# Bare rows at the opening, pairwise layer norm sums and the first tap of mixer A on ScalarE, in a two-layer hybrid decoder step on eight cores

## The chip, the cores and the metric

The kernel runs on the 8 cores of one Trainium2 chip. Each core works on its own sequence of the prompt and its own 16 of the 128 sample sequences; the cores don't talk to each other. The metric is the device time of the slowest core, in microseconds (us), as the median of several runs.

## The reference, cut to what matters

Layer 0 is the one that the change touches. In the reference:

```python
hn = x * rsqrt(mean(x*x) + EPS) * g                      # RMSNorm over 1024 features
a_bg, a_cg, a_x, a_z, b_val, b_gate, b_z = split(hn @ w_in)   # seven parts, 512 columns each
conv_a = causal width-3 depthwise conv of (a_cg * a_x)
y_a = a_bg * conv_a * silu(a_z)
glu = b_val * sigmoid(b_gate)
conv_b = causal width-31 depthwise conv of glu + bias
y_b = silu(layernorm(conv_b)) * silu(b_z)                # mean and variance over 512 features
h = x + concat(y_a, y_b) @ w_out
h = h + (p @ w_ple) * sigmoid(h @ w_pg)                  # then layer 1: pooling mixer, same shape
```

Layer 1 has the pooling mixer in the place of mixers A and B; a final RMSNorm follows. Per core there are 2048 prompt tokens and 128 sample tokens. The outputs are h after the final norm and the last rows of each mixer's inputs.

## The kernel before, in words

**Units.** The tokens of a core are five units: units 0 to 3 are 512 prompt tokens each, unit S (4) is the 128 sample tokens. Features lie on the 128 partitions in chunks, so x of a unit is 8 chunks of 128x512 (`h`, f32). Activations for TensorE are bf16 in `rows` (two sets: `hn` for normed rows, `yc` for the mixers' results). Phase 0 takes units 0 and 1 through both layers, phase 1 takes units 2, 3 and S.

**Weights.** They come in 41 pieces of 128x2048 (1 MB in DRAM, f32, turned into 512 KB of bf16 by POOL's software DMA), each of two chunks, through a ring of eight buffers; both phases load all 41. A piece is loaded when the last matmul that used its buffer eight pieces ago is done; the first few wait as written in `gpsimd_program`: piece 0 for the first x load, piece 1 and later for x12 (unit 1's third load).

**Loads of x.** Unit 0 and 1 have four loads of 512 KB each (`load_x`; x12 is unit 1, load 2): loads 0 and 2 of each unit on SP's queue, 1 and 3 on ScalarE's. Units 2 and 3 load once for the norm (into `wide`, `early`) and again as the residual: `again(2)` and `again(3)`, 2 MB on SP's queue, each after the store that empties `h`.

**Order of work.** Nothing is scheduled at run time. `build_plan` walks through the steps of TensorE, with a clock `p.now` in which a chunk of eight matmuls is 8, and `tensor` gives each following operation of ScalarE, VectorE and SP a due time after its matmuls. Each engine's list is then sorted by due time and executed in order, with semaphore waits in between. `staggered` interleaves the units: in phase 0, unit 1 comes `LAG0` steps behind unit 0; in phase 1, units 3 and S come 5 steps behind unit 2. `extra` puts further items at a step.

**Opening of layer 0.** For unit 0: squares (half on ScalarE, half on VectorE as `dsquare`), eight ones-matmuls `sum_` that add them over the partitions, `root` on ScalarE (Ln, Exp of -0.5, with table loads), eight `scale` on VectorE that write `hn`, then `opening`: TensorE goes through the eight k with v and g of chunk 0 side by side, so that each row is used as it comes. Unit 1 has the same at `LAG0` with v, g and z. Banks: a ring of six for products, two for sums; `take` waits until the operation that empties the bank is done.

**Mixers.** For each of four chunks j: `glu_` on VectorE from `th` (tanh on ScalarE) and the v bank, `shift` on SP (four DMAs of shifted copies into `Z`, a ring of three), `conv` on TensorE as 32 small matmuls (needs `wconv`, made by `wc`), then `xb` and `sqb` on ScalarE (value and square of conv plus bias); `xbb` casts to bf16, and `lnsum` adds both over partitions with 4 + 4 matmuls. Mixer A: `cgs`, `cx`, taps `a0`, `a1`, `a2` on VectorE, `ya0`, `ya`.

## Time and profile before

| | |
|---|---|
| median of 3 runs | 714.54 us (714.44 to 714.72) |
| the profiled execution, its own time | 713.57 us |
| its span, slowest core (core 3) | 712.0 us (all cores 708.8 to 712.0) |
| TensorE / VectorE / ScalarE busy | 673.0 / 434.8 / 330.6 us |
| mean granted TensorE clock | 0.993 |
| matmuls recorded | 4080 |

The span is from the first to the last instruction of a core; the run's time is a little longer. The time of the profiled execution differs from the median by the spread between runs. Engines work side by side, so busy times don't add up to the span.

### The profile page before, as it was taken

To read this page: it belongs to the slowest core of one execution; us is meant where nothing else is said; L and a number is where in the kernel's file an instruction comes from. 1 tells how busy PE (TensorE), PEld (TensorE's weight loads), DVE (VectorE), ACT (ScalarE), POOL (GpSimd) and SP (SyncE) were. 2 spreads that over 40 slices of the span, in tenths; PEclk is the share of its full clock that TensorE was granted. 3 is DMA by queue.
4 is the path that set the end of the run, shared out by engine and by line. 5 is a ranking of instruction groups with operands and counts; after the bars stand their busy time and mean duration, and the time that the engine had idled before them with its cause. 6 is when DMAs were issued, how large, how long until landed. Compare 5 with 4: busy or idle time off the path is not lost.

```text
span 712.0 us, 14321 instructions; the slowest of 8 cores (708.8 to 712.0 us)
## 1 busy us (share of the span) xinstructions
PE 673.0 (95%) x4080; PEld 322.1 (45%) x4080; DVE 434.8 (61%) x821; ACT 330.6 (46%) x582; POOL 49.7 (7%) x97
## 2 busy tenths in 40 slices
PE   0799999999999999999999999899999999999992
PEld 0334444444444444444445445455544455555540
DVE  1473139865677776487753246794567757855676
ACT  2533326553565323758623324454566533235573
POOL 0100001001010011100000001000101001010000
PEclk9999999999999999999999999999999999999997
DMA  8989699447072566965987899954604356371005
GB/s 217 165 161 185 102 172 159 79 62 111 12 112 42 83 89 159 160 156 77 237 141 181 163 227 163 175 77 83 110 12 89 60 113 129 90 120 31 2 30 240
DMA packets 32697, 85.05 MB, mean 119 GB/s; under 512 B 4832, under 2 KB 17632, under 8 KB 31200
## 3 DMA queue, kind: packets, MB, share of 16 engines
q0 software_dynamic: 13392, 45.85, 42.5%
q1 hardware_dynamic: 17216, 27.13, 14.9%
...
## 4 chain that ended last, share of the span: by engine, by line
PE 82%; DMA 7%; DVE 4%; issue 3%; ACT 1%; SPq 1%; DVEq 1%; POOL 0%; ACTq 0%; POOLq 0%
PE bank L514 26%; PE bank L597 17%; PE bank L606 15%; PE bank L622 7%; PE bank L551 4%; PE bank L612 4%; PE bank L523 3%; DMA h<-xp 3%; PE bank L585 2%; PE bank L645 2%; DMA wring<-wts 2%; DMA Z<-glu 1%; SPq L1107 1%; DMA Z<-glu_s 1%; PE bank L632 1%
## 5 line engine op out<-in xcount | busy, mean ns | idle before, releaser
L514 PE MATMUL bank<-rows,wring 128*128 128x512 bf16 (+1 forms) x1256 | 238.5, 346 | 3.5 <-DVE glu L883 1.6
L514 PEld LDWEIGHTS bank<-rows,wring 128*128 128x128 bf16 x1256 | 111.4, 98 | 125.0 <-issue 9.8
L606 PE MATMUL bank<-rows,wring 128*128 128x512 bf16 (+1 forms) x640 | 130.5, 347 | 0.0
L597 PE MATMUL bank<-rows,wring 128*128 128x512 bf16 (+1 forms) x640 | 120.6, 347 | 0.1
L606 PEld LDWEIGHTS bank<-rows,wring 128*128 128x128 bf16 x640 | 58.3, 98 | 62.8
L1072 POOL DMA_DIRECT2D wring<-wts x82 | 43.5, 532 | 595.6 <-PE bank L514 216.1
L966 DVE TENSOR_TENSOR h<-bank,h 128x512 f32<-128x512 f32 (+1 forms) x80 | 47.7, 610 | 57.6 <-PE bank L597 57.1
L597 PEld LDWEIGHTS bank<-rows,wring 128*128 128x128 bf16 x640 | 56.6, 98 | 57.0 <-issue 0.7
L676 ACT ACTIVATE stat<-h 128x512 bf16<-128x512 f32 (+1 forms) x100 | 53.9, 549 | 40.6 <-DVE h L978 35.5
L758 ACT ACTIVATE rows<-h 128x512 bf16<-128x512 f32 (+1 forms) x80 | 43.4, 562 | 59.4 <-DVE h L966 58.5
L972 DVE SCALAR_TENSOR_TENSOR at<-at,bank 128x512 f32<-128x512 f32 (+1 forms) x80 | 48.4, 605 | 28.1 <-ACT at L763 28.1
L763 ACT ACTIVATE at<-bank 128x512 f32<-128x512 f32 (+1 forms) x80 | 41.5, 525 | 32.7 <-PE bank L606 17.7
L978 DVE SCALAR_TENSOR_TENSOR h<-at,h 128x512 f32<-128x512 f32 (+1 forms) x80 | 48.9, 611 | 12.1 <-DVE at L972 11.9
L622 PE MATMUL bank<-rows,wring 128*128 128x512 bf16 (+1 forms) x288 | 54.8, 343 | 0.1
L840 DVE SCALAR_TENSOR_TENSOR rows<-h,pars,rt 128x512 bf16<-128x512 f32 (+1 forms) x64 | 38.3, 645 | 12.6 <-ACT rt L693 10.9
L585 PE MATMUL bank<-stat,onesb 128*128 128x512 bf16 (+1 forms) x120 | 26.7, 363 | 17.7 <-ACT stat L676 10.4
L612 PE MATMUL bank<-pT,wring 128*128 128x512 bf16 (+1 forms) x160 | 42.5, 347 | 0.0
L776 ACT ACTIVATE wide<-bank 128x512 f32<-128x512 f32 x32 | 18.8, 594 | 45.6 <-PE bank L622 24.8
L622 PEld LDWEIGHTS bank<-rows,wring 128*128 128x128 bf16 x288 | 25.7, 98 | 27.1 <-issue 0.2
L782 ACT ACTIVATE rows<-bank 128x512 bf16<-128x512 f32 (+1 forms) x40 | 20.3, 532 | 29.8 <-PE bank L514 29.7
L551 PE MATMUL bank<-Z,wconv 128*32 128x512 bf16 (+1 forms) x640 | 32.1, 349 | 2.1 <-DMA Z<-glu 2.1
L700 ACT ACTIVATE at<-bank 128x512 f32<-128x512 f32 (+1 forms) x20 | 10.2, 531 | 41.9 <-PE bank L514 33.8
...
## 6 DMA issues: line engine op xcount, KB each, us to landing
wring<-wts POOLq DMA_DIRECT2D x82, 512.0 KB, 7.0
...
h<-xp SPq DMA_DIRECT2D x4, 512.0 KB, 11.6
```

The costliest lines, as they stand in the source:

```text
L514: mm = pe.matmul(b[:, 0:T(t)], lhsT=wt(t, chunk, k), rhs=src[:, k, 0:T(t)], start=(k == 0), stop=(k == 7))
L551: mm = pe.matmul(flat(t, b[32 * q:32 * q + 32, 0:T(t)]), lhsT=wconv[:, j, m, q, :], rhs=tap(t, zt[:, q, :], 0, 4 * m, 38), start=(m == 0), ...
L597: mm = pe.matmul(b[:, 0:T(t)], lhsT=wt(t, chunk, k), rhs=yc(t)[:, k, 0:T(t)], start=(k == 0), stop=(k == 7))
L606: mm = pe.matmul(b[:, 0:T(t)], lhsT=wt(t, (f"gate{l}", oc), k), rhs=hb(t)[:, k, 0:T(t)], start=(k == 0), stop=(k == 7))
L612: mm = pe.matmul(ple(t, b), lhsT=wt(t, (f"ple{l}", oc), k), rhs=pT[su(t)][:, k, 0:T(t)], start=(k == 0), stop=(k == 1))
L622: mm = pe.matmul(b[:, 0:T(t)], lhsT=wt(t, chunk, k), rhs=hn(t)[:, k, 0:T(t)], start=(k == 0), stop=(k == 7))
L676: act.activation(out=squared(t, n)[:, k, 0:T(t)], in_=x_in(t, n)[:, k, 0:T(t)], func=AF.Square).then_inc(*up("sq", (t, n, k)))
L758: act.activation(out=hb(t)[:, oc, 0:T(t)], in_=h[su(t)][:, oc, 0:T(t)], func=AF.Copy).then_inc(*up("hb", (t, l, oc)))
L966: dve.tensor_tensor(out=x, in0=bank(("out", t, l, oc))[:, 0:T(t)], in1=x, op=ALU.add).then_inc(*up("hmid", (t, l, oc)))
L972: dve.scalar_tensor_tensor(out=x, in0=x, scalar=1.0, in1=ple(t, bank(("ple" if t < S else "gate", t, l, oc))), op0=ALU.add, op1=ALU.mult). ...
L978: dve.scalar_tensor_tensor(out=hx, in0=x, scalar=0.5, in1=hx, op0=ALU.mult, op1=ALU.add).then_inc(*up("hend", (t, l, oc)))
L1072: pool.dma_start(out=wring[n % NSLOT][:], in_=wts[i]).then_inc(*up(f"w{n % NSLOT}", (p, i), 16))
```

## The change

1. **Bare rows.** For g and v of chunks 0 and 1 of units 0 and 1 (`RAW`), TensorE multiplies bare rows: x times the norm's gain, without the root (`bare_`, kept in the place of `yc`). When the root is there, `rescale` on VectorE multiplies the four banks by it in place. `opening` of unit 0 has v and g of chunk 0, that of unit 1 v and g of chunks 0 and 1 at once; the eight sums of squares go in between their matmuls. All squares of both units are on ScalarE. Unit 1's opening comes at step 3 of unit 0, the rest of it ten steps behind, which is the place it had.
2. **Order.** v, g of chunk 1 now come ahead of z of chunks 0 and 1, in the plan and in the weight pieces. The wconv products come first on VectorE. Pieces 0 and 1 are issued at once; all eight x loads are on SP's queue; ScalarE's queue has the three small constant loads.
3. **Layer norm sums by pairs.** ScalarE writes the squares in f32 (two at a time in `stat`), VectorE adds values and squares of two chunks in f32 and writes bf16 (`xbb`, `sqp` for j = 1, 3), and `lnsum` has 2 + 2 matmuls.
4. **First tap.** `a0` is a Copy with a scale per partition on ScalarE instead of a tensor_scalar on VectorE; its tiles have a ring of their own, so `window` and `a0` got waits.
5. **Unit 3's second load.** `again(3)` at step 34 of phase 1 instead of 22.

```diff
-LAG0 = 6
-WC = 40
+LAG0 = 10
+WC = (-4, -3, 0.5, 1.5)
+SQ1 = 37.5
...
-PIECES = ([[("v", 0), ("g", 0)], [("z", 0), ("v", 1)], [("g", 1), ("z", 1)], [("cg", 0), ("ax", 0)], [("v", 2), ("g", 2)], [("z", 2), ("bg", 0)],
+PIECES = ([[("v", 0), ("g", 0)], [("v", 1), ("g", 1)], [("z", 0), ("z", 1)], [("cg", 0), ("ax", 0)], [("v", 2), ("g", 2)], [("z", 2), ("bg", 0)],
...
-OPENING = {0: (("v", 0), ("g", 0)), 1: (("v", 0), ("g", 0), ("z", 0))}
+OPENING = {0: (("v", 0), ("g", 0)), 1: (("v", 0), ("g", 0), ("v", 1), ("g", 1))}
+RAW = (("g", 0), ("v", 0), ("g", 1), ("v", 1))
+
+
+def raw(t, name, j):
+
+    return t < 2 and (name, j) in RAW
...
 def tensor(p, name, t, *rest):
     opening = OPENING.get(t, ())
     if opening and (name, *rest) == opening[0]:
         p.put("PE", p.now, "opening", t)
-        p.now += 8 * len(opening)
+        p.now += 8 * len(opening) + 8
+        p.rooted[t] = p.now + 10
+        root(p, ((t, 0),), 1, 1, t == 1, True, 14)
...
+    if raw(t, name, rest[0] if rest else 0):
+        e = max(e, p.rooted[t] + 2 * RAW.index((name, rest[0])))
+        p.put("DVE", e, "rescale", t, name, *rest)
+        e += 3
...
-        p.put("DVE", e + 4 * f, "xbb", t, *rest)
+        if rest[0] % 2:
+            p.put("DVE", e + 4 * f, "xbb", t, *rest)
+            p.put("DVE", e + 7 * f, "sqp", t, *rest)
...
         for i, tap in enumerate(("cx", "a0", "a1", "a2")):
-            p.put("DVE", e + 4 * i * f, tap, t, *rest)
+            p.put("ACT" if tap == "a0" else "DVE", e + (0, 4, 10, 14)[i] * f, tap, t, *rest)
...
+def root(p, which, wait=1, pace=3, load=True, back=True, later=0):
...
-            p.put("DVE", p.now + wait + 12 + pace * (1 if t < S else 0.4) * k, "scale", t, n, k)
+            p.put("DVE", p.now + wait + 12 + later + pace * (1 if t < S else 0.4) * k, "scale", t, n, k)
...
-    c = [("v", t, 0), ("g", t, 0), ("z", t, 0), ("v", t, 1), ("g", t, 1), ("z", t, 1), ("cg", t, 0), ("ax", t, 0), ("conv", t, 0),
+    c = [("v", t, 0), ("g", t, 0), ("v", t, 1), ("g", t, 1), ("z", t, 0), ("z", t, 1), ("cg", t, 0), ("ax", t, 0), ("conv", t, 0),
...
-    for i in range(len(first) + lag):
+    for i in range(max(len(first), lag + len(others[0]))):
...
-            if i >= lag:
+            if 0 <= i - lag < len(o):
...
-    for k in range(0, 8, 2):
+    for k in range(8):
         square(p, 0, 0, k, k)
-        p.put("DVE", k, "dsquare", 0, 0, k + 1)
-    total(p, 0, 0, range(8))
-    root(p, ((0, 0),), load=False)
-    p.put("ACT", p.now + 5, "constants")
-    p.now += 30
+        p.put("DVE", k, "bare", 0, k)
     for j in range(4):
-        p.put("DVE", p.now + WC + 10 * j, "wc", j)
-    squares(p, 1, p.now + 8)
+        p.put("DVE", WC[j], "wc", j)
+    for k in range(8):
+        square(p, 1, 0, k, SQ1 + k)
+        p.put("DVE", 20 + k if k < 4 else 38 + k / 4, "bare", 1, k)
     for ph in range(2):
-            extra = {LAG0 - 2: [lambda: total(p, 1, 0, summed(1, 0)), lambda: root(p, ((1, 0),))]}
+            extra = {3: [lambda item=item: tensor(p, *item) for item in even_steps(b)[:4]]}
...
-            staggered(p, even_steps(a), [even_steps(b)], LAG0, extra)
+            staggered(p, even_steps(a), [even_steps(b)[4:]], LAG0, extra)
         else:
             extra = {3: [lambda: total(p, 1, 2, summed(1, 2)), lambda: root(p, ((1, 2),), 1, 12)],
                      12: [lambda: p.put("ACT", p.now, "store", 1, 0), lambda: p.put("ACT", p.now + 8, "store", 1, 1)],
-                     16: [lambda: p.put("SP", p.now, "again", 2)], 22: [lambda: p.put("SP", p.now, "again", 3)]}
+                     16: [lambda: p.put("SP", p.now, "again", 2)], 34: [lambda: p.put("SP", p.now, "again", 3)]}
...
+    def wholeb(t, j):
+
+        return stat[su(t)][:, 2 + 2 * (j % 2):4 + 2 * (j % 2), 0:T(t)].rearrange("p k t -> p (k t)").bitcast(F32)
...
             into = [take((name, t, j), (emptied[name], (t, j))) for name, j in OPENING[t]]
             for k in range(8):
-                pe.wait_ge(*past("hn", (t, 0, k)))
+                if k == 7:
+                    sum_(t, 0, k)
+                pe.wait_ge(*past("bare", (t, k)))
                 for (name, j), b in zip(OPENING[t], into):
                     if k == 0:
                         use(pe, t, (name, j), ("proj", (name, t, j)))
-                    mm = pe.matmul(b[:], lhsT=wt(t, (name, j), k), rhs=hn(t)[:, k, :], start=(k == 0), stop=(k == 7))
+                    mm = pe.matmul(b[:], lhsT=wt(t, (name, j), k), rhs=bare(t)[:, k, :], start=(k == 0), stop=(k == 7))
                     if k == 7:
                         mm.then_inc(*up("proj", (name, t, j)))
+                if k < 7:
+                    sum_(t, 0, k)
 
...
+            if j == 0 and t < 2:
+                for k in range(8):
+                    pe.wait_ge(*past("hn", (t, 0, k)))
...
-            for name, first, emptied in (("lm", 0, ("xc", (t, 3))), ("lq", 4, ("lnv", t))):
+            for name, first, emptied in (("lm", 0, ("xc", (t, 3))), ("lq", 6, ("lnv", t))):
...
-                for j in range(4):
-                    pe.wait_ge(*past("xbb" if first == 0 else "sqb", (t, j)))
-                    mm = pe.matmul(moment(name, t), lhsT=c512[:], rhs=stat[su(t)][:, first + j, 0:T(t)], start=(j == 0), stop=(j == 3))
+                for j in (1, 3):
+                    pe.wait_ge(*past("xbb" if first == 0 else "sqp", (t, j)))
+                    mm = pe.matmul(moment(name, t), lhsT=c512[:], rhs=stat[su(t)][:, first + j // 2, 0:T(t)], start=(j == 1), stop=(j == 3))
...
+            if j > 1:
+                act.wait_ge(*past("sqp", (t, 1)))
+            act.activation(out=wholeb(t, j), in_=bank(("conv", t, j))[:, 0:T(t)], func=AF.Square, bias=pa[:, j, 3:4]).then_inc(*up("sqb", (t, j)))
...
+        def a0(t, j):
+            i, before = mixed.take(("mx", t, j), ("ya", (t, j)))
+            if before is not None:
+                act.wait_ge(*past(*before))
+            if t == 2:
+                act.wait_ge(*past("pd", (1, 7)))
+            act.wait_ge(*past("cx", (t, j)))
+            act.activation(out=flat(t, dt_[i][:, 0:T(t)]), in_=tap(t, cx_row(t, j), 2, 0, 10), func=AF.Copy, scale=pa[:, j, 0:1]).then_inc(*up("a0", (t, j)))
...
-        load_x(act, 0, 1)
-        load_x(act, 0, 3)
         act.dma_start(out=pars[:], in_=par).then_inc(*up("parin", 0, 16))
-        load_x(act, 1, 1)
-        load_x(act, 1, 3)
+        act.dma_start(out=csts[:], in_=cst).then_inc(*up("cst", 0, 16))
+        act.dma_start(out=wcvs[:], in_=wcv).then_inc(*up("wcv", 0, 16))
...
+        def bare_(t, k):
+            dve.wait_ge(*x_there(t, 0, k))
+            dve.tensor_scalar(out=bare(t)[:, k, :], in0=h[t][:, k, :], scalar1=pb[:, k, 0:1], scalar2=None, op0=ALU.mult).then_inc(*up("bare", (t, k)))
+
+        def rescale(t, name, j):
+            b = bank((name, t, j))
+            dve.wait_ge(*past("proj", (name, t, j)))
+            dve.wait_ge(*past("root", (t, 0)))
+            dve.tensor_tensor(out=b[:], in0=b[:], in1=rt[c.where("rt", (t, 0))][:], op=ALU.mult).then_inc(*up("rescaled", (name, t, j)))
...
-            dve.tensor_copy(out=stat[su(t)][:, j, 0:T(t)], in_=xb(t, j)).then_inc(*up("xbb", (t, j)))
+            dve.tensor_tensor(out=stat[su(t)][:, j // 2, 0:T(t)], in0=xb(t, j - 1), in1=xb(t, j), op=ALU.add).then_inc(*up("xbb", (t, j)))
+
+        def sqp(t, j):
+            dve.wait_ge(*past("sqb", (t, j)))
+            dve.tensor_tensor(out=stat[su(t)][:, 6 + j // 2, 0:T(t)], in0=wholeb(t, 0), in1=wholeb(t, 1), op=ALU.add).then_inc(*up("sqp", (t, j)))
...
-        def a0(t, j):
-            row, x = cx_row(t, j), take(("mx", t, j), ("ya", (t, j)))
-            dve.wait_ge(*past("cx", (t, j)))
-            v = flat(t, x[:, 0:T(t)])
-            dve.tensor_scalar(out=v, in0=tap(t, row, 2, 0, 10), scalar1=pa[:, j, 0:1], scalar2=None, op0=ALU.mult).then_inc(*up("a0", (t, j)))
...
-            dve.wait_ge(*past("xbb", (t, j)))
+            dve.wait_ge(*past("xbb", (t, j | 1)))
...
+                if t in (0, 2):
+                    for last in ((1,), (3, S))[t // 2]:
+                        dve.wait_ge(*past("ya", (last, 3)))
...
-                pool.wait_ge(*past("proj", (("g", 0, 0), ("v", 0, 1), ("z", 0, 1), ("ax", 0, 0))[n - 4]))
+                pool.wait_ge(*past("proj", (("g", 0, 0), ("g", 0, 1), ("z", 0, 1), ("ax", 0, 0))[n - 4]))
...
-        pool.wait_ge(*past("x00", 0))
         weights(0)
+        weights(1)
         pool.wait_ge(*past("x12", 1))
-        for n in range(1, 2 * NP):
+        for n in range(2, 2 * NP):
...
-            for k in (0, 2):
+            for k in range(4):
```

## Rows read from the trace of the kernel before

**Rows 1.** The page, busy time: us, share of the span, instructions.

```profile
PE 673.0 (95%) x4080; PEld 322.1 (45%) x4080; DVE 434.8 (61%) x821; ACT 330.6 (46%) x582; POOL 49.7 (7%) x97
```

**Rows 2.** Windows of 10 us: busy time by engine, clock, DMA share.

```profile
core 3: us, PE busy (x) PEld busy (x) DVE busy (x) ACT busy (x) POOL busy (x), PEclk, DMA share, GB/s
...
10.00:20.00 10.00, 3.15 (x7) 0.92 (x7) 2.78 (x8) 1.27 (x3) 0.00 (x0) 1.00 0.99 243
...
440.00:450.00 10.00, 7.94 (x97) 4.12 (x96) 10.00 (x19) 7.35 (x12) 0.53 (x1) 1.00 1.01 252
...
460.00:470.00 10.00, 9.79 (x70) 5.35 (x69) 9.89 (x27) 8.05 (x14) 0.53 (x1) 1.00 0.37 54
```

**Rows 3.** The chain of waits, three places: start us, us, what.

```profile
45.60 1.73 PE bank L514 x8
...
52.72 10.36 PE bank L514 x48
...
498.19 0.45 PE bank L606 x8
```

**Rows 4.** Timeline of the opening: start us, us, engine, line, what.

```profile
8.54 0.66 POOL L1072 DMA_DIRECT2D wring<-wts  x1 [7.85 <-DMA h<-xp]
...
21.38 5.39 DVE L840 SCALAR_TENSOR_TENSOR rows<-h,pars,rt 128x512 bf16<-128x512 f32 x8 [3.08 <-ACT rt L693]
...
22.38 5.36 PE L534 MATMUL bank<-rows,wring 128*128 128x512 bf16 x16 [2.60 <-DVE rows L840]
```

**Rows 5.** DMA queues from 2 to 22 us: packets, MB, share of 16 engines.

```profile
q1 hardware_dynamic: 576, 2.10, 43.9%
q10 hardware_dynamic: 837, 2.17, 35.0%
q0 software_dynamic: 144, 0.52, 14.8%
```

**Rows 6.** DMA issues from 0 to 15 us: size, us to landing.

```profile
wring<-wts POOLq DMA_DIRECT2D x1, 512.0 KB, 13.1
```

**Rows 7.** DMA of POOL: queue 20 to 30, 30 to 46 us; piece 1.

```profile
q0 software_dynamic: 306, 1.12, 79.5%
...
q0 software_dynamic: 571, 2.06, 75.1%
...
wring<-wts POOLq DMA_DIRECT2D x1, 512.0 KB, 7.6
```

**Rows 8.** Groups by line and form: count, busy us, mean ns, idle before.

```profile
L758 ACT ACTIVATE rows<-h 128x512 bf16<-128x512 f32 x64 | 40.1, 629 | 59.4 <-DVE h L966 58.5
...
L840 DVE SCALAR_TENSOR_TENSOR rows<-h,pars,rt 128x512 bf16<-128x512 f32 x48 | 33.7, 745 | 11.6 <-ACT rt L693 9.8 <-PE bank L606 1.7
...
L752 ACT ACTIVATE at<-wide,pars 128x512 f32<-128x512 f32 x16 | 12.7, 809 | 5.8 <-DVE wide L947 5.4 <-DVE rows L952 0.2
...
L923 DVE TENSOR_TENSOR dt<-bank,dt 128x512 f32<-128x512 f32 x16 | 11.0, 688 | 21.1 <-PE bank L514 20.9
...
L907 DVE TENSOR_SCALAR dt<-cx,pars 128x512 f32<-128x512 f32 x16 | 7.7, 484 | 1.0
...
L888 DVE CAST stat<-wide 128x512 bf16<-128x512 f32 x16 | 6.8, 425 | 24.7 <-ACT wide L714 24.7
```

**Rows 9.** Timeline of TensorE in phase 1, the end of the mixers.

```profile
435.43 1.89 PE L575 MATMUL bank<-stat,c 128*128 128x512 bf16 x8
...
447.18 2.41 PE L551 MATMUL bank<-Z,wconv 128*32 128x512 bf16 x64 [2.06 <-DMA Z<-glu]
...
475.02 2.33 PE L514 MATMUL bank<-rows,wring 128*128 128x512 bf16 x16 [0.45 <-ACT at L723]
```

**Rows 10.** Timeline of SP's queue in the same stretch.

```profile
434.34 2.66 SPq L1107 DMA_DIRECT2D Z<-glu  x4
437.10 0.51 SPq L1114 DMA_DIRECT2D h<-xp  x1
437.72 0.58 SPq L1140 DMA_DIRECT2D nb_p<-gl  x1
```

More of the change, by code:

```diff
@@ L99, in __init__ @@
         self.now, self.items, self.behind = 0.0, {"PE": [], "ACT": [], "DVE": [], "SP": []}, {}
+        self.rooted = {}
     def put(self, engine, when, *item):
@@ L205, in squares @@
         square(p, t, 0, k, when + gap * k)
-def root(p, which, wait=1, pace=3, load=True, back=True):
+def root(p, which, wait=1, pace=3, load=True, back=True, later=0):
     p.put("ACT", p.now + wait, "root", which, load, back)
@@ L413, in hb, with bare, made @@
         return hn(t)
+    def bare(t):
+        return yc(t)
+    def made(name, t, j):
+        return past("rescaled", (name, t, j)) if raw(t, name, j) else past("proj", (name, t, j))
     def yc(t):
@@ L454, in squared @@
         return stat[0 if (t, n) == (3, 0) else su(t)]
+    def wholeb(t, j):
+        return stat[su(t)][:, 2 + 2 * (j % 2):4 + 2 * (j % 2), 0:T(t)].rearrange("p k t -> p (k t)").bitcast(F32)
     def squares_there(t, n, k):
-        return past("sqd" if (t, n) == (0, 0) and k % 2 else "sq", (t, n, k))
+        return past("sq", (t, n, k))
     def x_there(t, n, k):
@@ L520, in v @@
             for k in range(8):
-                if j == 0:
+                if j == 0 and t >= 2:
                     pe.wait_ge(*past("hn", (t, 0, k)))
-                mm = pe.matmul(b[:, 0:T(t)], lhsT=wt(t, ("v", j), k), rhs=hn(t)[:, k, 0:T(t)], start=(k == 0), stop=(k == 7))
+                src = bare(t) if raw(t, "v", j) else hn(t)
+                mm = pe.matmul(b[:, 0:T(t)], lhsT=wt(t, ("v", j), k), rhs=src[:, k, 0:T(t)], start=(k == 0), stop=(k == 7))
             mm.then_inc(*up("proj", ("v", t, j)))
@@ L698, in th @@
             x = take(("th", t, j), ("glu", (t, j)))
-            act.wait_ge(*past("proj", ("g", t, j)))
+            act.wait_ge(*made("g", t, j))
             act.activation(out=x[:, 0:T(t)], in_=bank(("g", t, j))[:, 0:T(t)], func=AF.Tanh, scale=0.5).then_inc(*up("th", (t, j)))
@@ L717, in sqb @@
             act.wait_ge(*past("pconv", (t, j)))
-            act.activation(out=stat[su(t)][:, 4 + j, 0:T(t)], in_=bank(("conv", t, j))[:, 0:T(t)], func=AF.Square, bias=pa[:, j, 3:4]).then_inc(*up("sqb", (t, j)))
+            if j > 1:
+                act.wait_ge(*past("sqp", (t, 1)))
+            act.activation(out=wholeb(t, j), in_=bank(("conv", t, j))[:, 0:T(t)], func=AF.Square, bias=pa[:, j, 3:4]).then_inc(*up("sqb", (t, j)))
         def cgs(t, j):
@@ L804, in twice @@
             act.activation(out=glu_s[:, j, :], in_=glu_s[:, j, :], func=AF.Copy, scale=2.0).then_inc(*up("twice", j))
-        stages = {"square": square, "logexp": logexp, "constants": constants, "early": early, "store": store, "twice": twice, "root": root, "th": th, "szb": szb, "xb": xb_, "sqb": sqb, "cgs": cgs, "sza": sza, "m2": m2,
+        stages = {"square": square, "logexp": logexp, "early": early, "store": store, "twice": twice, "root": root, "th": th, "szb": szb, "xb": xb_, "sqb": sqb, "cgs": cgs, "a0": a0, "sza": sza, "m2": m2,
                   "lnroot": lnroot, "sln": sln, "hb": hb_, "tg": tg, "ue": ue, "szc": szc}
-        load_x(act, 0, 1)
-        load_x(act, 0, 3)
         act.dma_start(out=pars[:], in_=par).then_inc(*up("parin", 0, 16))
-        load_x(act, 1, 1)
-        load_x(act, 1, 3)
+        act.dma_start(out=csts[:], in_=cst).then_inc(*up("cst", 0, 16))
+        act.dma_start(out=wcvs[:], in_=wcv).then_inc(*up("wcv", 0, 16))
         logexp()
@@ L865, in glu_ @@
             dve.wait_ge(*past("th", (t, j)))
-            dve.wait_ge(*past("proj", ("v", t, j)))
+            dve.wait_ge(*made("v", t, j))
             if t in (1, 2, 3):
@@ L914, in a2 @@
         def a2(t, j):
-            row, v = cx_row(t, j), flat(t, dt_[c.where("dt", ("mx", t, j))][:, 0:T(t)])
+            row, v = cx_row(t, j), flat(t, dt_[c.where("mx", ("mx", t, j))][:, 0:T(t)])
             dve.wait_ge(*past("a1", (t, j)))
@@ L919, in ya0 @@
         def ya0(t, j):
-            x = dt_[c.where("dt", ("mx", t, j))]
+            x = dt_[c.where("mx", ("mx", t, j))]
             dve.wait_ge(*past("proj", ("bg", t, j)))
@@ L925, in ya @@
         def ya(t, j):
-            x = dt_[c.where("dt", ("mx", t, j))]
+            x = dt_[c.where("mx", ("mx", t, j))]
             dve.wait_ge(*past("sza", (t, j)))
@@ L1046, in yc_ @@
                                      op0=ALU.mult, op1=ALU.mult).then_inc(*up("yc", (t, m)))
-        stages = {"scale": scale, "dsquare": dsquare, "wc": wc, "add": add, "glu": glu_, "xbb": xbb, "cx": cx_, "a0": a0, "a1": a1, "a2": a2, "ya0": ya0, "ya": ya, "lnv": lnv,
+        stages = {"scale": scale, "bare": bare_, "rescale": rescale, "wc": wc, "add": add, "glu": glu_, "xbb": xbb, "sqp": sqp, "cx": cx_, "a1": a1, "a2": a2, "ya0": ya0, "ya": ya, "lnv": lnv,
                   "xc": xc, "xn": xn, "yb": yb, "hmid": hmid, "gp": gp, "hend": hend, "window": window, "pd": pd, "yc": yc_}
```

12 lines of the change are left out of this document (3 added, 9 removed).

## The prediction

> **What bounds the kernel.** I read the page's busy shares first, then the windows of 10 us, then the timelines of the opening, and last the stalls. TensorE is busy 673.0 of the 712.0 us span, VectorE 434.8, ScalarE 330.6 [rows 1]. The windows of 10 us show where the other 39 us lie [rows 2]: TensorE works 3.15 us of the second stretch of 10 us, as little in the first, and from the fourth on nearly all of each; until 690 us the largest hole is in 440 to 450 (7.94 busy); the last 12 us are unit 3's final norm and stores, which the change leaves alone. The granted clock is 1.00 in these rows. So the end is set by TensorE's work from about 28 us on, and three things can move it: an earlier start, fewer matmuls, a new stall.
>
> One matmul of 512 columns costs 10.36/48 = 0.2158 us back to back [rows 3]. With that I turn the opening into lost time. Opening(1) ends at 45.60 us, where the 8 matmuls of ax(0,0) follow [rows 3]; by then TensorE has done 8 + 16 + 5x8 + 8 (sums) + 24 = 96 matmuls = 20.7 us. Lost: 24.9 us. It started late because the first projection waited for the chain last square, sums, root, scale (first scaled row at 21.38, first projection at 22.38) [rows 4], and then for piece 1 of the weights, which POOL issues only when x12 is there and which landed 7.6 us later [rows 7].
>
> **Part 1, the opening.** Bare rows drop the root from the path of the first matmuls: x times the gain goes in, and the root multiplies four banks afterwards. What is left is when the transfers land. Before, all eight x loads and piece 0 had landed by 21.6 us: piece 0, the last, is issued when x00 is there (8.54 [rows 4]) and takes 13.1 us [rows 6]; the DMA engines are filled in that stretch (shares 43.9 + 35.0 + 14.8 = 93.7% of 20 us) [rows 5]. Piece 1 now joins them. A piece costs 75.1% x 16 / (2.06/0.524) = 3.1 us of all engines from 30 to 46 us, and 79.5% x 10 / (1.12/0.524) = 3.7 us from 20 to 30 [rows 7]. So the last of x13 (unit 1's fourth load) and piece 1 lands at 24.7 to 25.3; I take 25.2, as three small constant loads move ahead too.
>
> Now the order in the new lists. Opening(0) follows the loads of unit 0: four loads are half of (43.9 + 35.0)% of 20 us, 7.9 us of engine time. With a start near 3 us and 1 us to land (estimates: 3 + 15.8 + 3.1 are the 21.6 above) x03 comes at 12 us if x goes first and at 18 if both pieces, 6.2 us, share; its last two k cost a square (0.63) and two bare rows. A bare row is a tensor_scalar from f32 to bf16, which no row shows: it lies by the cast's 0.425 and the f32 tensor_scalar's 0.484 [rows 8], and at 1x of VectorE's rate at 0.69 like a tensor_tensor (then 0.4 us later in all); I take 0.48. It ends near 20; then v and g of chunk 1, 16 matmuls, to 23.5. Opening(1) takes four banks at once, and with a ring of six the last two are those of v(0,0) and g(0,0), so it waits for th(0,0) and glu(0,0). On VectorE glu(0,0) is planned at 40, behind all eight bare rows of unit 1 (the last at 38.75). **So VectorE's order makes TensorE wait for x13**: 25.2, two bare rows to 26.2, glu 0.69 like the other operations with two inputs [rows 8], 26.9. There the four rescales have room: a tensor_tensor from PSUM back into PSUM is in no row; the one from PSUM to SBUF took 0.69 and scale 0.75, and twice that would still fit; hidden, as rescale g and v of (0,0) lie before x13's landing. Opening(1) with its sums is 40 matmuls, 8.6 us, to 35.5. Done then: 24 + 16 + 40 = 80 matmuls = 17.3 us; lost 18.2. The scales of unit 0 (eight in 5.39 us), behind glu(0,1) at 29.8, end at 35.2, just in time for z(0,0). **Gain 24.9 - 18.2 = 6.7 us.** Earliest case: were VectorE never held by x13, 23.5 + 8.6 = 32.1 and the gain is 10.1.
>
> What comes due next: piece 2 (z) waits on POOL for x12 as before, is issued at about 23.5 and lands by the 7.6 us of piece 1 at 31 to 32, needed at 35.5; pieces 3 and 4 at 3 to 4 us each stay ahead. The first unit-1 projection from scaled rows, z(1,0), comes 56 matmuls later, near 47.7. VectorE gets the sums' root at about 36 and owes four rescales (2.6), two glu with their copies (1.7) and eight scales with one cx between (6.1): 46.5. A cover of about 1 us; past it, each us VectorE is late is one lost. The squares that moved (four from VectorE at 0.69 to ScalarE, which also does unit 1's) and the wconv products (now ahead of the bare rows, waiting for the constants) are hidden by the loads: ScalarE and VectorE work 1.27 and 2.78 us of 10 there [rows 2]. If constants took to 10 us, VectorE would still catch up before x03.
>
> **Which queue the loads share.** x now goes on SP's queue alone, against piece 0 and 1 on POOL's from the start. Before, piece 0 took 13.1 us beside two queues of x, for some 3 us of engine time, so it was held back. That is about a quarter of the engines; two pieces at a quarter would be through at 25 us, with x, and with one queue of x less beside them sooner, so I take x13 as the last. If they are held back still, piece 1 is last, v and g of chunk 1 run 25.2 to 28.7, opening(1) to 37.3, and the gain is 5.0. The Trainium skill ("DMA: Bandwidth & Descriptors", queues, rings and completion order) says each engine takes turns between the queue rows that have work, packet by packet; by it x loses the half of its turns that the ScalarE queue gave it, so x03 comes late (about 18 us) and x13 last, which is the case of the sum; it would be 6.7 by the page and 5.0 by the held-back row.
>
> **Part 2, layer norm sums by pairs.** lnsum falls from 8 to 4 matmuls per unit: 4 units x 4 x 0.2158 = 3.45 us, and four of 128 columns at 0.45/8 = 0.056, 0.22 us [rows 3]. But conv(3,3) at 447.18 waits 2.06 us for its shift, which SP began to issue at 434.34, ahead of lnsum(2) at 435.43 [rows 9, 10]. The 0.86 us that lnsum(2) saves only lengthens that wait. **Gain 2.8 us.** On VectorE a unit trades four casts (0.425) for four tensor_tensors (0.69): +1.1 us. lnsum's second group now waits for VectorE's last pair sum, two tensor_tensors (1.4 us) after ScalarE's square; hidden, as lnsum stands behind two more chunks of the unit and the other unit's (over 5 us).
>
> **Part 3, tap 0 on ScalarE.** VectorE loses 4 x 0.484 = 1.9 us a unit, so it has 0.8 us less with part 2. ScalarE gains 20 activations; with a scale per partition no row is the same: between the plain copy's 0.629 and the 0.809 of the silu with scale and bias [rows 8], some 0.7, so 13 us in all on an engine at 46%. Each waits for cx on VectorE with ScalarE's later work behind it (cgs, sza, which empty banks for TensorE). VectorE then waits for it in a1, two crossings where there was none. In the stretch 460 to 470 ScalarE is at 8.05 and VectorE at 9.89 [rows 2], and cgs cost TensorE 0.45 us at 475.02 [rows 9]. Bounds: 0, and one activation (0.7) at each of the two ends of a phase, 1.4; I take 0.5 lost.
>
> **Part 4, unit 3's second load.** It moves from step 22 to 34 in the plan. SP only executes its list in order: after this load at 437.10 its next item is nb_p at 437.72, without a wait [rows 10], and that is planned after step 37. The last shifts are planned at step 21. No SP item lies between steps 22 and 34, so the list, and the time of issue, stay as they are. Cost 0. If it did move, it could give back at most the 2.06 us of the stall and the 0.86 hidden in it.
>
> **Sum.** -6.7 - 2.8 + 0.5 = -9.0 us. The profiled execution has 713.57 us with a span of 712.0; the median is 714.54. 714.54 - 9.0 = 705.5; the profile should show a span of 703.
>
> **Rivals.** (A) Piece 1 last, by the held-back row: gain 5.0 in the opening, 707.2. Chance 0.17. (B) The opening's gain is partly given back because z(1,0) or cg(0,0) waits for VectorE, 1 to 3 us: the cover was 1 us and three estimates are in it; against it, VectorE has only that to do there. 707.5. Chance 0.15. (C) Better: x13 earlier than the total allows, or the conv(3,3) stall gone: 2 to 3 us more, 703. Chance 0.12; against it, the DMA engines are full, and the SP list is the same. (D) The other side: tap 0 blocks ScalarE. 20 activations, each held by cx behind VectorE's backlog; from 0.45 us of TensorE per activation on it eats the whole 9 us, and at 0.6 us the time is 714.5 - 9.5 + 12 = 717. For it: VectorE is at 9.9 of 10 us in one stretch. Against it: with a ring of six banks at 1.7 us per chunk there is slack for a late bank, and TensorE's present waits for ScalarE and VectorE are 0.45 us at most. Chance 0.04. The sum's own case has 0.52 (range 704 to 707).
>
> A change within 0.2% (1.4 us, about what a measurement of this kernel can tell) needs D near its turning point. D's 0.04 and 0.01 of B's far end divide into 0.02 for that and 0.03 for slower; faster is 0.95. The range takes in A, B and most of C: 702.5 to 709.5.
>
> **What would show it.** Opening(1)'s first matmul near 27 us, named as waiting for glu on VectorE; z(0,0) near 35.5; lnsum with 4 matmuls per unit; the second 2 MB load on SP issued right behind the last shift, with nb_p behind it; the wait of conv(3,3) near 2.9 us. I am wrong if TensorE waits after 36 us for hn, if opening(1) starts at 29 (A), or if a wait for ScalarE at a bank appears several times per phase (D).

## The result: less than half of the forecast gain

The changed kernel took 712.51 us (median of ten, 711.33 to 713.65) beside 714.76 us for the kernel before: a ratio of 0.9955, 95% interval 0.9943 to 0.9968, which is 3.2 us less (2.3 to 4.1). The two medians alone are 2.3 us apart; the text goes by the ratio, which uses only executions in the chip's usual, faster state. Forecast were 9.0 us less, and 705.5 us, in a range up to 709.5. The profiled execution took 711.33 us with a span of 709.7 us (before 713.57 and 712.0).

The page of the changed kernel, busy time, which answers [rows 1]:

```profile
PE 668.4 (94%) x4060; PEld 320.2 (45%) x4060; DVE 439.6 (62%) x821; ACT 344.8 (49%) x606; POOL 49.5 (7%) x97
```

TensorE has 4.6 us less to do, but the span is only 2.3 us shorter: its idle time grew from 39.0 to 41.3 us. The waits of TensorE, summed by what ended them (us in total, times, longest):

```profile
PE bank L562 <- DVE rows L883: 19.0, 1, 19.0
...
PE bank L562 <- DVE glu L927: 1.6, 1, 1.6
```

The first row is the story: TensorE waits 19.0 us for the first bare row. Not all of that could go: piece 0 of the weights landed near 14.7 us. The timeline of the opening shows why (it answers [rows 4]):

```profile
7.44 1.15 ACT L709 ACTIVATE stat<-h 128x512 bf16<-128x512 f32 x2 [3.68 <-DMA h<-xp]
7.64 0.38 DVE L1105 TENSOR_SCALAR pars<-pars 128x2 f32<-128x2 f32 x4 [5.85 <-DMA pars<-par]
...
15.63 0.23 DVE L895 TENSOR_SCALAR wcvs<-wcvs 128x128 f32<-128x128 f32 x1 [7.61 <-DMA wcvs<-wcv]
15.96 2.36 DVE L897 TENSOR_TENSOR wconv<-csts,wcvs 128x1024 bf16<-128x1024 f32 x2
18.24 0.48 DVE L883 TENSOR_SCALAR rows<-h,pars 128x512 bf16<-128x512 f32 x1
...
18.98 1.01 PE L562 MATMUL bank<-rows,wring 128*128 128x512 bf16 x2 [18.98 <-DVE rows L883]
...
21.20 1.15 ACT L709 ACTIVATE stat<-h 128x512 bf16<-128x512 f32 x2 [5.00 <-DMA h<-xp]
...
21.30 3.25 DVE L883 TENSOR_SCALAR rows<-h,pars 128x512 bf16<-128x512 f32 x8
...
27.07 1.89 PE L549 MATMUL bank<-rows,wring 128*128 128x512 bf16 x8
...
28.32 1.29 DVE L889 TENSOR_TENSOR bank<-bank,rt 128x512 f32<-128x512 f32 x2 [2.60 <-ACT rt L726]
...
32.25 1.02 PE L562 MATMUL bank<-rows,wring 128*128 128x512 bf16 x4 [1.56 <-DVE glu L927]
...
40.88 3.62 PE L539 MATMUL bank<-rows,wring 128*128 128x512 bf16 x16
...
45.62 3.61 PE L539 MATMUL bank<-rows,wring 128*128 128x512 bf16 x16 [1.13 <-DVE glu L927]
```

x00 landed at 7.4 us, and the gains were there by 7.6. But VectorE's list is headed by the wconv products, which need the constant wcv, and that landed at 15.6. Two products stand ahead of the first bare row, and two more beside the next ones, 1.2 us each. x03 (the fourth pair of squares) landed at 21.2. Opening(0) ended, and chunk 1 began, at 27.07; opening(1) at 32.25, z(0,0) at 40.88; cg(0,0) then waited 1.13 us more. At z(0,0) TensorE had done 80 matmuls, 17.3 us: lost were 23.6, with the 1.13 us 24.7. Before it was 24.9. **The opening gave 0.2 us in place of 6.7.** That is read on one core of each kernel. Over the eight cores, chunk 1 of the changed kernel begins between 25.5 and 27.1 us, median 26.4; the first matmul of conv, with 104 matmuls done before the change and 112 after it, gives medians of 24.8 and 24.3 us lost, so 0.5 us gained.

The queues of the changed kernel from 0 to 21.2 us (packets, MB, share of 16 engines), and two issues with size and time to landing:

```profile
q1 hardware_dynamic: 796, 2.93, 52.8%
q0 software_dynamic: 288, 1.05, 30.1%
q10 hardware_dynamic: 432, 0.14, 3.1%
...
wcvs<-wcv ACTq DMA_DIRECT2D x1, 64.0 KB, 13.6
...
pars<-par ACTq DMA_DIRECT2D x1, 28.0 KB, 6.5
```

The 64 KB of wcv took 13.6 us while the engines were full. And when x03, the last of unit 0's 2.10 MB, landed, its queue (q1) had moved 2.93 MB: 0.83 MB of unit 1 had overtaken its last part. The Trainium skill ("DMA: Bandwidth & Descriptors", on two DMAs through one engine) says that nothing orders transfers across the 16 engines; these rows agree.

The rest of the gain, as the start of the same work in both profiled executions (slowest cores, us):

| | before | after | earlier by |
|---|---|---|---|
| out projections of phase 0 | 143.67 | 142.12 | 1.55 |
| lnsum(2) | 435.43 | 434.30 | 1.13 |
| lnsum(3) | 459.06 | 456.63 | 2.43 |
| out(2) | 477.19 | 474.31 | 2.88 |
| end of the span | 712.0 | 709.7 | 2.3 |

The steps come with the layer norm sums. Single cores differ by up to 4 us in these marks; the medians of the eight cores are 1.8 us earlier at lnsum(2), 2.4 at lnsum(3) and 2.9 at out(2). TensorE in phase 1 after the change, and SP's queue there (they answer [rows 9] and [rows 10]):

```profile
434.30 1.03 PE L608 MATMUL bank<-stat,c 128*128 128x512 bf16 x4
...
444.76 2.40 PE L584 MATMUL bank<-Z,wconv 128*32 128x512 bf16 x64 [1.63 <-DMA Z<-glu]
...
466.98 4.72 PE L539 MATMUL bank<-rows,wring 128*128 128x512 bf16 x32 [0.85 <-DVE dt L965]
```

```profile
433.47 2.49 SPq L1152 DMA_DIRECT2D Z<-glu  x4
436.06 0.53 SPq L1159 DMA_DIRECT2D h<-xp  x1
436.69 0.58 SPq L1185 DMA_DIRECT2D nb_p<-gl  x1
```

lnsum has 4 matmuls where 8 stood. The wait for dt (ya0 of mixer A empties a bank) grew from 0.21 to 0.85 us. The second x load of unit 3 is issued where it was, between the last shift and nb_p.

The prices, by line and form (count, busy us, mean ns, idle before), beside [rows 8]:

```profile
L767 ACT ACTIVATE dt<-cx,pars 128x512 f32<-128x512 f32 x16 | 11.6, 722 | 33.2 <-DVE cx L948 33.2
...
L883 DVE TENSOR_SCALAR rows<-h,pars 128x512 bf16<-128x512 f32 x16 | 6.7, 478 | 0.3 <-DMA h<-xp 0.3
L889 DVE TENSOR_TENSOR bank<-bank,rt 128x512 f32<-128x512 f32 x8 | 5.2, 691 | 3.9 <-ACT rt L726 3.9
```

A bare row costs 0.478 us (taken: 0.48), tap 0 on ScalarE 0.722 (some 0.7), a rescale from PSUM into PSUM 0.691 (0.69). No price was off. What was off is when things were there.

### The profile page after: what moved, and what is told of

Same layout as the page of the kernel before. It is cut to its first block, busy times and chain, and to the rows that moved or that the text cites. A ratio compares the mean times of both kernels' runs of the same rounds, so it can differ in the third digit from the quotient of the medians.

```text
span 709.7 us, 14361 instructions; the slowest of 8 cores (707.2 to 709.7 us)
## 1 busy us (share of the span) xinstructions
PE 668.4 (94%) x4060; PEld 320.2 (45%) x4060; DVE 439.6 (62%) x821; ACT 344.8 (49%) x606; POOL 49.5 (7%) x97
## 4 chain that ended last, share of the span: by engine, by line
PE 85%; DVE 4%; issue 3%; DMA 3%; ACT 2%; SPq 1%; DVEq 1%; ACTq 0%
PE bank L539 27%; PE bank L630 17%; PE bank L639 15%; PE bank L655 7%; PE bank L584 4%; PE bank L645 4%; PE bank L549 3%; PE bank L618 3%; PE bank L678 2%; DMA wcvs<-wcv 2%; PE bank L562 2%; DMA Z<-glu 1%; PE bank L665 1%; SPq L1152 1%; DVE glu L927 1%
## 5 line engine op out<-in xcount | busy, mean ns | idle before, releaser
L709 ACT ACTIVATE stat<-h 128x512 bf16<-128x512 f32 (+1 forms) x104 | 56.1, 552 | 49.1 <-DVE h L1020 34.7
L807 ACT ACTIVATE at<-bank 128x512 f32<-128x512 f32 (+1 forms) x80 | 41.5, 526 | 33.3 <-PE bank L639 18.4
L562 PE MATMUL bank<-rows,wring 128*128 128x512 bf16 x48 | 14.7, 419 | 20.6 <-DVE rows L883 19.0
## 6 DMA issues: line engine op xcount, KB each, us to landing
wide<-xp ACTq DMA_DIRECT2D x2, 2048.0 KB, 11.3
```

The lines of the kernel that those rows point to most:

```text
L709: act.activation(out=squared(t, n)[:, k, 0:T(t)], in_=x_in(t, n)[:, k, 0:T(t)], func=AF.Square).then_inc(*up("sq", (t, n, k)))
```

## The experiments

Ratios are to the kernel before, run beside each on the same chip, with a 95% interval; us are that ratio times 714.

**Run 1, the layer norm pairs alone**, in the kernel before:

```diff
-            p.put("DVE", e + 4 * f, "xbb", t, *rest)
+            if rest[0] % 2:
+                p.put("DVE", e + 4 * f, "xbb", t, *rest)
+                p.put("DVE", e + 7 * f, "sqp", t, *rest)
```

> The kernel before with the layer norm sums by pairs alone; all else as before. Theory 1 (the opening gave nothing, the pairs gave the gain): lnsum of each prompt unit takes 0.9 us instead of 1.7, 3.45 + 0.22 us fewer matmuls in all, less what the wait of conv(3,3) swallows (0.9): 2.8 to 3.6 us faster, 711.0 to 711.9. Rival (VectorE's later pair sum makes TensorE wait at lnsum, and the gain came from the opening): within 1 us of before, and a wait at the lnsum matmuls.

0.9975 (0.9959 to 0.9991): 1.8 us less (0.6 to 2.9). One wait of its TensorE, where the kernel before has 0.2:

```profile
PE bank L520 <- DVE dt L935: 1.4, 1, 1.4
```

The gain is below the 2.8 to 3.6 us expected. The pairs work, and there is one new wait: it is 1.3 to 1.6 us on every core, where all cores had 0.2 before. VectorE's 1.1 us more per unit would explain it, but no run isolates that.

**Run 2, the first tap alone** on ScalarE, in the kernel before:

```diff
-                p.put("DVE", e + 4 * i * f, tap, t, *rest)
+                p.put("ACT" if tap == "a0" else "DVE", e + (0, 4, 10, 14)[i] * f, tap, t, *rest)
```

> The kernel before with the first tap of mixer A on ScalarE alone. Theory 1: near nothing; the one wait that grew, that of a bank for ya0 near 467 us, goes from 0.2 to 0.9, so 0 to 0.8 us slower, 714.5 to 715.3. Rival (ScalarE held by cx is what ate the opening's gain): 3 to 6 us slower, with bank waits for ScalarE in several places.

0.9998 (0.9988 to 1.0008): nothing, within 0.9 us either way, where 0 to 0.8 us more had been expected. Rival D is out.

**Run 3, the opening alone**: the changed kernel with norm sums and tap as before (the two edits above undone).

> The changed kernel with the layer norm sums and the first tap as before: the opening and its order alone. Theory 1: opening(1) starts at 31 to 32 us as in the changed kernel, VectorE's first product waits for the constants until 15 us; from 1.4 us faster to 0.5 us slower than before, 713.1 to 715.0. Rival (the opening gives the 6.7 us of the forecast and the other parts take it back): 707 to 709.

0.9993 (0.9984 to 1.0002): 0.5 us less (1.1 less to 0.1 more), as expected. Its trace has the same marks as the changed kernel's (opening(1) and the projection after z):

```profile
31.95 1.02 PE L560 MATMUL bank<-rows,wring 128*128 128x512 bf16 x4 [1.56 <-DVE glu L914]
45.32 2.96 PE L537 MATMUL bank<-rows,wring 128*128 128x512 bf16 x13 [1.13 <-DVE glu L914]
```

The three parts alone add up to 2.4 us, within the intervals of the whole's 3.2. The missing 6 us belong to the opening.

**Run 4, the products later**: the changed kernel with

```diff
-WC = (-4, -3, 0.5, 1.5)
+WC = (7.5, 23.5, 130, 140)
```

> The changed kernel, but VectorE's four wconv products stand behind the bare rows: the first after unit 0's, the second after unit 1's first four, the others at 130 and 140 of the plan. Theory 1 (VectorE's list is blocked by the constants that head it): the first bare row is made as x00 lands, near 8 us instead of 18; opening(0) is then bound by x03 (21.2) and ends near 24.3 instead of 27.1; opening(1) starts at 29.5 instead of 32.2; 2.5 to 3 us faster than the changed kernel, 709 to 710. Rival (the loads alone set the opening: x03 lands at 21.2 and x13 after it, so the constants cost nothing): within 0.8 us of the changed kernel, 711.7 to 713.3.

0.9965 (0.9951 to 0.9978), 2.5 us less: no better than the change itself, where 2.5 to 3 us more had been expected. The constants had been in the way, and with them gone two other things took over:

```profile
21.80 1.89 PE L549 MATMUL bank<-rows,wring 128*128 128x512 bf16 x8
...
24.06 0.88 DVE L883 TENSOR_SCALAR rows<-h,pars 128x512 bf16<-128x512 f32 x2 [0.37 <-DMA h<-xp]
24.86 1.22 DVE L897 TENSOR_TENSOR wconv<-csts,wcvs 128x1024 bf16<-128x1024 f32 x1
...
26.00 1.29 DVE L889 TENSOR_TENSOR bank<-bank,rt 128x512 f32<-128x512 f32 x2
...
30.02 1.86 PE L562 MATMUL bank<-rows,wring 128*128 128x512 bf16 x4 [4.60 <-DVE glu L927]
...
41.60 3.62 PE L539 MATMUL bank<-rows,wring 128*128 128x512 bf16 x16
```

Chunk 1 starts at 21.80, 5.3 us before that of the changed kernel (medians of the eight cores: 21.9 and 26.4). But the rescale, ready at about 23, stands behind unit 1's bare rows, which wait for their loads, and a product: glu(0,0) comes late, TensorE stands 4.60 us, and opening(1) starts only 2.2 us earlier. Then it runs slowly. Windows of this run (us, then busy and count of each engine, granted clock, DMA share, GB/s):

```profile
30.00:36.00 6.00, 5.97 (x15) 2.16 (x16) 5.11 (x9) 3.29 (x5) 0.00 (x0) 0.50 1.03 138
36.20:41.00 4.80, 4.80 (x24) 2.20 (x23) 1.45 (x3) 0.00 (x1) 0.00 (x0) 1.00 1.04 200
```

Fifteen matmuls in 6 us at a granted clock of 0.50 (1.2 GHz), then 24 in 4.8 us at 1.00 (2.4 GHz). Opening(1) takes 11.6 us instead of 8.6, and z(0,0) is at 41.60, later than in the changed kernel. This core has the longest opening(1): on the other seven the wait is 3.6 to 4.7 us, the granted clock from 30 to 36 us 0.59 to 0.85, and opening(1) takes 9.9 to 11.3 us.

**Run 5, products late and glu(0,0) ahead of the last rows**: run 4 with

```diff
-WC = (7.5, 23.5, 130, 140)
+WC = (7.5, 45, 130, 140)
-        p.put("DVE", 20 + k if k < 4 else 38 + k / 4, "bare", 1, k)
+        p.put("DVE", 38 + k / 4 if k < 4 else 40.5 + k / 20, "bare", 1, k)
```

> Run 4 with VectorE's list changed: the eight bare rows of unit 1 stand behind the rescales of g and v of (0,0), four of them behind glu(0,0) too, and the second wconv product later. Run 4 showed TensorE through with chunk 1 at 25.3 us and idle for 4.6 us until glu(0,0), behind those rows, and then 6 us at granted clock 0.50. Theory 2 (the place of unit 1's bare rows in VectorE's list holds opening(1), and the idle time costs the clock too): rescale starts near 22.8 us instead of 26.0, opening(1) starts at 25.5 to 27, runs at full clock and ends at 34 to 36 instead of 41.6; z(0,0) waits for the scales until about 36: 4 to 5 us faster than run 4, 706.5 to 708.5. Rival (the loads of x1 and the second root only shift the wait to z(0,0), cg(0,0) or z(1,0)): within 1 us of run 4.

0.9923 (0.9905 to 0.9941): 5.5 us less (4.2 to 6.8). That is 3.0 us better than run 4, where 4 to 5 had been expected.

```profile
13.99 1.01 PE L562 MATMUL bank<-rows,wring 128*128 128x512 bf16 x2 [13.99 <-DMA wring<-wts]
...
20.51 0.88 DVE L883 TENSOR_SCALAR rows<-h,pars 128x512 bf16<-128x512 f32 x2 [5.33 <-DMA h<-xp]
...
22.43 1.89 PE L549 MATMUL bank<-rows,wring 128*128 128x512 bf16 x8
...
23.68 1.30 DVE L889 TENSOR_TENSOR bank<-bank,rt 128x512 f32<-128x512 f32 x2 [0.83 <-ACT rt L726]
...
27.61 1.02 PE L562 MATMUL bank<-rows,wring 128*128 128x512 bf16 x4 [1.56 <-DVE glu L927]
...
37.47 3.61 PE L539 MATMUL bank<-rows,wring 128*128 128x512 bf16 x16 [1.06 <-DVE rows L878]
```

The first matmul now waits for piece 0 of the weights and the last rows for x03, and for no product. z(0,0) is 3.4 us earlier than in the changed kernel, and the gain over the kernel before is 2.3 us larger than its 3.2 (2.3 to 4.1). From the start of chunk 1 to opening(1) it is 5.18 us here, and 5.18 in the changed kernel: root, two rescales, four bare rows, glu. That chain, from the end of opening(0), sets opening(1), and not the landing of x13: the distance is 5.18 us in runs 10 and 11 too, and the same within 0.1 us on every core of these four kernels.

**Run 6, half of x on ScalarE's queue behind the constants**: run 5 with

```diff
+        for t in range(2):
+            for k in (1, 3):
+                load_x(act, t, k)
...
-            for k in range(4):
+            for k in (0, 2):
```

> Run 5 with x01, x03, x11 and x13 back on ScalarE's queue, behind the constants. If a queue's share of the engines goes by turns between queues, x gets more against pieces 0 and 1: x03 lands near 17 instead of 20 to 21 us and piece 0 later than 14.7 (its landing in the changed kernel). Theory: opening(0) then starts with piece 0 and ends 1 to 2 us earlier or later as the two cross; the total within 1.5 us of run 5. Rival (the queues don't matter, the engines are full either way): x03 at 20 to 21 us as before.

1.0039 (1.0025 to 1.0053): 2.8 us more than before and 8 more than run 5, where at most 1.5 had been expected either way. x01 landed only at 25.2:

```profile
25.25 2.46 DVE L886 TENSOR_SCALAR rows<-h,pars 128x512 bf16<-128x512 f32 x6 [17.79 <-DMA h<-xp]
```

**Run 7, TensorE kept busy**: run 4 with twenty extra matmuls ahead of opening(1):

```diff
+            if t == 1:
+                for _ in range(20):
+                    pe.matmul(psum[7][:], lhsT=onesb[:], rhs=stat[0][:, 0, :], start=True, stop=True)
```

> Run 4 with 20 matmuls of no use (ones times unit 0's first squares, into the sum bank not yet in use) between g(0,1) and opening(1), so that TensorE doesn't idle while it waits for glu(0,0). The output is unchanged. Theory 2: opening(1) starts as late as in run 4 (about 30 us) but at granted clock 1.00, and takes 8.7 us instead of 11.6: 2.5 to 3 us faster than run 4, 708.5 to 709.5. Rival (the slow stretch is due to something other than the idle time, for instance rows not ready): no change against run 4.

```profile
25.04 4.48 PE L555 MATMUL bank<-stat,onesb 128*128 128x512 bf16 x20
29.78 1.02 PE L565 MATMUL bank<-rows,wring 128*128 128x512 bf16 x4 [0.26 <-issue]
...
38.41 1.89 PE L539 MATMUL bank<-rows,wring 128*128 128x512 bf16 x8
```

```profile
30.00:36.00 6.00, 6.00 (x29) 2.74 (x28) 5.05 (x8) 3.10 (x5) 0.00 (x0) 1.00 1.02 157
```

29 matmuls in the window where run 4 had 15, at a granted clock of 1.00, and z(0,0) at 38.41 where run 4 had 41.60. The idle time of run 4 cost its clock. On this pair of cores z(0,0) comes 3.2 us earlier, in the medians of the eight cores 1.7 us. The time, 0.9960 (0.9938 to 0.9981), can't be told from run 4's, where 2.5 to 3 us less had been expected; how much of the gain reaches the end stays open.

**Run 8, unit 3's second load really later**: the kernel before with

```diff
-                     16: [lambda: p.put("SP", p.now, "again", 2)], 22: [lambda: p.put("SP", p.now, "again", 3)]}
+                     16: [lambda: p.put("SP", p.now, "again", 2)], 34: [lambda: p.put("SP", p.now, "again", 3)]}
...
+            if t == 3:
+                sp.wait_ge(*past("proj", ("bg", 3, 2)))
```

> The kernel before with again(3) held until bg(3,2) (step 32) is done, so that the load really moves, as the changed plan's step 34 did not make it do. Theory (the wait of conv(3,3) is from other traffic and differs by core): the load is issued near 465 instead of 437 us, and the time stays within 0.7 us of before. Rival C (the load delays the shift of (3,3)): the wait of conv(3,3), 2.06 us on the slowest core, is gone on all cores, 1 to 2 us faster.

The load is issued at 464.51 where it was 437.10 [rows 10], and the wait for Z is still there, in the second fence:

```profile
464.51 0.33 SPq L1116 DMA_DIRECT2D h<-xp  x1
```

```profile
PE bank L551 <- DMA Z<-glu: 1.4, 1, 1.4
```

1.0007 (0.9994 to 1.0020). The shift's wait is not this load's doing; rival C is out.

**Run 9, x split as before, constants behind it**: run 5 with

```diff
+        load_x(act, 0, 1)
+        load_x(act, 0, 3)
         act.dma_start(out=pars[:], in_=par).then_inc(*up("parin", 0, 16))
+        load_x(act, 1, 1)
+        load_x(act, 1, 3)
+        act.dma_start(out=csts[:], in_=cst).then_inc(*up("cst", 0, 16))
+        act.dma_start(out=wcvs[:], in_=wcv).then_inc(*up("wcv", 0, 16))
...
-            for k in range(4):
+            for k in (0, 2):
```

> Run 5 with the x loads on two queues as in the kernel before (x01 and x03 ahead of the gain parameters on ScalarE's queue, x11 and x13 behind, the two small constants last). Run 6 showed that x01 behind the constants landed only at 25 us: a queue whose packets are small moves slowly while the others are full. Theory 3 (each queue gets turns by packets, so the split and the size of packets decide who lands when, and not the sum of bytes): x03 lands at 14 to 17 us, piece 0 at 15 to 18 instead of 14, opening(0) ends within 1.5 us of run 5 (22.4), the total within 1.5 us of run 5, 707 to 710. Rival (two queues as such were what made run 6 slow): 712 or more.

1.0017 (1.0002 to 1.0032): 1.2 us more, outside the 707 to 710 expected. x came early, as meant, but the gains did not:

```profile
14.55 2.19 ACT L709 ACTIVATE stat<-h 128x512 bf16<-128x512 f32 x4 [4.29 <-DMA h<-xp]
21.91 0.38 DVE L1109 TENSOR_SCALAR pars<-pars 128x2 f32<-128x2 f32 x4 [20.12 <-DMA pars<-par]
```

28 KB behind two loads took 19.8 us, and every bare row needs them. The expectation had overlooked that. The rival's number came out, but the trace names this wait and not two queues as such.

**Run 10, constants at the head of SP's queue**, products first as in the change, rows as in run 5:

```diff
-WC = (7.5, 45, 130, 140)
+WC = (-4, -3, 0.5, 1.5)
...
+        sp.dma_start(out=csts[:], in_=cst).then_inc(*up("cst", 0, 16))
+        sp.dma_start(out=wcvs[:], in_=wcv).then_inc(*up("wcv", 0, 16))
```

(the same two lines leave ScalarE's queue)

> Run 5 with the two constant loads at the head of SP's queue, ahead of x00, and the wconv products at the head of VectorE's list as in the changed kernel. Theory 3: 112 KB in small packets take SP's queue some 2 to 4 us against pieces 0 and 1 alone; the products are done before 12 us and cost nothing, x03 lands 2 to 3 us later than in run 5 (20.5), so opening(0) ends 2 to 3 us later: 1 to 3 us slower than run 5, 709.5 to 711.5. Rival (the constants were late only because they sat on ScalarE's queue; 112 KB are 0.4 us of the engines): within 0.7 us of run 5 or faster.

707.98 us; 0.9910 (0.9883 to 0.9936), 6.4 us less: the best of the study, though not to be told from run 5.

```profile
5.41 0.23 DVE L893 TENSOR_SCALAR wcvs<-wcvs 128x128 f32<-128x128 f32 x1 [1.09 <-DMA wcvs<-wcv]
...
22.61 1.89 PE L549 MATMUL bank<-rows,wring 128*128 128x512 bf16 x8
...
27.79 1.02 PE L562 MATMUL bank<-rows,wring 128*128 128x512 bf16 x4 [1.56 <-DVE glu L925]
```

wcv takes 3.8 us instead of 13.6, and two of the products run while VectorE has no x yet; the other two still stand between bare rows. The price is that x00 lands at 13.55 us instead of 7.4; it costs nothing, as x03, the last, is there at 19.38. The 1 to 3 us more than run 5 that had been expected did not come. Chunk 1 starts 4.5 us earlier than in the changed kernel (27.07).

**Run 11, the order alone**: the changed kernel with only the edit to the bare rows of run 5.

> The changed kernel with one edit: unit 1's bare rows behind the rescales and glu(0,0) in VectorE's list, as in run 5; the constants and the wconv products stay at its head. Theory 2: glu(0,0) runs right behind th(0,0), at 30.2 instead of 31.1 us, opening(1) starts near 31 instead of 32.2, 0.8 to 1.3 us faster than the changed kernel. Rival (the whole gain of run 5 over the changed kernel, 3 us, is from this order): 708 to 709.

0.9972 (0.9953 to 0.9991), 2.0 us less: the same as the change, where 0.8 to 1.3 us less than the change had been expected. On its profiled core opening(1) starts at 30.07, and its opening(0) had ended early by as much (root at 24.72 instead of 26.90): wcv had landed 0.9 us earlier, and TensorE's slow start (below) had ended at 21.0 instead of 24.4. The distance is again 5.2 us. The edit only changes which four bare rows stand between rescale and glu(0,0). In the changed kernel opening(0) ends at 27 us, when x12 (26.6) and x13 (27) have landed, so it does not matter which rows wait for them.

## Why the prediction was wrong

**The failed step is in part 1: "It ends near 20", said of opening(0).** It ended at 27.07, 7.1 us later, and two terms under it were wrong. The direction, faster, was right, but most of what made it so was the layer norm sums; the opening, meant to bring three quarters of the gain, brought next to nothing.

- "If constants took to 10 us, VectorE would still catch up before x03": they took to 15.6, and the four products (1.22 us each) then stood between the bare rows. Runs 5 and 10 take this out in two ways and start chunk 1 at 22.43 and 22.61, so it is some 4.5 us (medians of the eight cores: 26.4 in the changed kernel, 21.8 and 21.7 in runs 5 and 10). How it comes to that: the last product ended at 21.4, and 18 of opening(0)'s 24 matmuls still lay ahead. From 21.93 they took 5.14 us: 3.9 us of work at 0.216 each, and 1.3 us because the first of them ran at half rate. The prediction had counted 0.14 MB of constants as next to nothing, which they are for the engines' total, and not asked how long one waits for them.
- "x03 ... at 18 if both pieces ... share": it landed at 21.2, in run 5 at 20.5. The sum of bytes was right (2.06 MB of that queue by 17.5 us), the order within the queue was not. This is the remaining 2.5 us: in run 5 chunk 1 starts 1.9 us after x03, as in the forecast (18 to 20). The half rate stood in no term. The 16 matmuls in 5.36 us of [rows 4] could not show it, as they follow VectorE's eight scaled rows in 5.39 us; the seven sums ahead of them in the same trace, 3.15 us from 16.64 on, are 0.45 us each.

**What followed.** Opening(1) was to start at 26.9 and started at 32.25, 5.35 late; the idle time before it shrank from the forecast 3.4 to 1.56 us, which took up the rest. Then cg(0,0) waited 1.13 us for glu(1,0), which the sum did not have. 5.35 + 1.13 = 6.5, the whole of 6.7 - 0.2.

**"So VectorE's order makes TensorE wait for x13"**: the named releaser, glu on VectorE, is in the trace, the reason is not. x13 landed near 27 us, not at 25.2, and yet nothing on the way to opening(1) waited for it in the changed kernel or in runs 4, 5, 10 and 11. The rescales, called hidden, and the root ahead of them are on the path in the changed kernel and in runs 5, 10 and 11 (5.2 us from chunk 1's start to opening(1)). The order the prediction describes did cost once opening(0) ended early (run 4): of the wait of 4.60 us, 1.56 is there in run 5 too, and 3.0 is the price of unit 1's first rows and a product ahead of the rescales, and the clock fell with it. (In that plan the last of unit 1's rows has 39.75, not 38.75; it is ahead of glu(0,0)'s 40 either way.) So two obstacles stood in series: taking away the first alone gave nothing (run 4), the second alone nothing (run 11), both together 2.3 us (run 5), by intervals that just don't touch: 2.3 to 4.1 and 4.2 to 6.8. Runs 11 and 5 differ in the place of the products alone, and runs 11 and 10 in the place of the constants' loads alone: 3.5 and 4.4 us. One piece of that chain, the four bare rows (1.7 us) between rescale and glu(0,0), was not tried elsewhere.

**Which queue.** x, not piece 1, was last, as taken; chunk 1 never waited for a weight, so rival A is out. The rule of turns between queues, cited from the Trainium skill ("DMA: Bandwidth & Descriptors", queues, rings and completion order) for x03 coming late, fits too: it came at 21.2 us. That the small loads would come late as well stood in no term of the sum.

**Part 2.** Forecast 2.8, alone 1.8 (0.6 to 2.9): the mechanism is right, the size high. A term put at nothing is in it: the +1.1 us on VectorE, after which the wait for ya0 grew by 1.2 us in run 1 and by 0.6 in the changed kernel, where VectorE no longer has tap 0. The wait at conv(3,3), forecast to grow to 2.9, was 1.63. It differs by core, from none to 2.06 us before and from none to 1.79 after, so that the swallowed 0.86 was sized on one core of eight.

**Part 3.** Forecast 0.5 lost, measured 0.1 less (0.9 less to 0.6 more); the lower bound, 0, was the better value. **Part 4.** Right: the list of SP is the same, and moving the load for real changes nothing.

**Rival B** occurred at its lower end: cg(0,0) waits 1.13 us for VectorE's glu(1,0) in the changed kernel. Its other half, a wait for scaled rows, is only in the faster openings (1.06 us at z(0,0) in run 5).

**The chance.** 0.95 for faster held. The range did not: every case, A to D, let opening(0) end near 20, so the range had no term for the one that failed.
